# Which expert rank gets no fixed row slots: the last one, or one that is planned with four quarters

**Trace summary.** One profiled execution on the slowest core, in us unless ns is written; L12 is line 12 of the kernel. 1 busy time (PEld: TensorE's weight loads), 2 busy tenths in 40 slices (PEclk: granted clock), 3 DMA queues, 4 the chain that ended last, 5 costly groups with the idle time before them and its releaser, 6 DMA issues.

```text
span 2365.5 us, 34534 instructions
## 1 busy us (share of the span) xinstructions
PE 1993.6 (84%) x14259; PEld 1109.3 (47%) x14260; DVE 880.3 (37%) x1878; ACT 398.5 (17%) x797; POOL 256.1 (11%) x240
## 2 busy tenths in 40 slices
PE   2986968877689999999996749877859999999894
PEld 2464763666554443434342327664644444444342
DVE  1463652427432222222221555353462333333234
ACT  0331322320011111111110013323211111111010
POOL 1120220011111111111111102120110000000000
PEclk9998998999699999999998879888979999999997
DMA  9214141782259999999993812101229999898960
GB/s 261 82 57 147 64 141 54 233 270 105 91 205 420 414 399 370 416 388 398 364 391 146 339 43 72 57 31 53 97 104 395 420 359 411 352 384 334 417 253 33
DMA packets 165876, 565.97 MB, mean 239 GB/s; under 512 B 18568, under 2 KB 101256, under 8 KB 114776
## 3 DMA queue, kind: packets, MB, share of 16 engines
q1 hardware_dynamic: 141488, 497.92, 54.1%
q0 software_dynamic: 18848, 64.20, 7.2%
q10 hardware_dynamic: 5384, 1.64, 0.4%
HBM read 551.00 MB, written 27.36 MB: 245 GB/s over the span
## 4 chain that ended last, share of the span: by engine, by line
PE 69%; DVE 15%; DMA 5%; issue 5%; ACT 3%; POOL 2%; SPq 0%; DVEq 0%; ACTq 0%; POOLq 0%
PE bank L760 66%; DVE U L1615 7%; ACT U L1380 3%; DMA ring<-in_w_mod 2%; POOL rout L596 2%; PE bank L1188 1%; DMA U<-in_moe_w 1%; DVE X L1615 1%; DVE U L2103 1%; PE bank L1032 1%; DMA ring<-in_w_out 1%; DVE U L1765 1%; DVE stats L1624 1%; DVE stats L1625 1%; DMA ring<-in_moe_w 1%
## 5 line engine op out<-in xcount | busy, mean ns | idle before, releaser
L760 PE MATMUL bank<-U 128*128 128x128 bf16 (+9 forms) x5144 | 939.5, 397 | 66.7 <-ACT U L1380 22.6
L760 PEld LDWEIGHTS bank<-U 128*128 128x128 bf16 (+6 forms) x5144 | 424.6, 130 | 383.4 <-issue 292.9
L1380 ACT ACTIVATE U<-bank 128x512 f32<-128x512 f32 (+6 forms) x508 | 244.6, 497 | 1506.4 <-PE bank L760 1305.7
L760 PE MATMUL bank<-ring,U 128*32 128x512 f32 (+3 forms) x1680 | 468.5, 556 | 31.1 <-ACT U L1380 12.2
L760 PE MATMUL bank<-EW,U 128*32 128x512 f32 (+2 forms) x984 | 313.9, 601 | 9.1 <-ACT U L1380 6.5
L760 PEld LDWEIGHTS bank<-ring,U 128*32 128x32 f32 (+2 forms) x1680 | 186.6, 144 | 183.3 <-issue 145.5
L2103 DVE SCALAR_TENSOR_TENSOR U<-bank,idxf,U 128x256 f32<-128x256 f32 x76 | 36.8, 484 | 515.4 <-ACT U L1380 515.4
L760 PE MATMUL bank<-hT,U 128*32 128x512 f32 (+2 forms) x592 | 209.1, 602 | 2.7 <-DVE U L2192 2.7
L1615 DVE TENSOR_TENSOR U<-U,bank 128x512 f32<-128x512 f32 (+1 forms) x224 | 129.0, 579 | 203.0 <-PE bank L760 125.7
L1615 DVE TENSOR_TENSOR U<-U 128x512 f32<-128x512 f32 (+6 forms) x207 | 184.8, 941 | 18.3 <-DMA U<-y_dram 16.9
L760 PE MATMUL bank<-ring,hT 128*128 128x256 f32 (+1 forms) x864 | 183.7, 375 | 0.0
(11 more groups left out here) (199 smaller groups left out, 1273.6 us busy)
## 6 DMA issues: line engine op xcount, KB each, us to landing
U<-in_moe_w SPq DMA_DIRECT2D x150, 1024.0 KB, 15.6
ring<-in_moe_w SPq DMA_DIRECT2D x104, 1024.0 KB, 14.3
EW<-in_moe_w SPq DMA_DIRECT2D x78, 1024.0 KB, 14.1
hT<-in_moe_w SPq DMA_DIRECT2D x52, 1024.0 KB, 13.2
ring<-in_w_mod SPq DMA_DIRECT2D x48, 1024.0 KB, 5.7
ring<-in_w_in SPq DMA_DIRECT2D x22, 1024.0 KB, 6.6
ring<-in_w_out SPq DMA_DIRECT2D x8, 1024.0 KB, 5.4
U<-y_dram POOLq DMA_DIRECT2D x4, 2048.0 KB, 10.0
```

The lines of the kernel that those rows point to most:

```text
L760: return nc.tensor.matmul(o, lhsT, rhs, start=start, stop=stop)
L1380: return nc.scalar.activation(o, i, f, **kw)
```

**Starting point.**

| what | us |
|---|---|
| median of three runs | 2367.61 |
| the profiled execution's own time | 2367.31 |
| its span | 2365.5 |
| PE busy | 1993.6 (84%) |
| VectorE (DVE) busy | 880.3 (37%) |
| ScalarE (ACT) busy | 398.5 (17%) |
| GpSimd (POOL) busy | 256.1 (11%) |

**Computes.**

```python
N_EXPERTS, TOP_K, EXPERT_HIDDEN, D_MODEL = 64, 8, 256, 1024

def moe_ffn(h, router_w, router_bias, w1, w3, w2, sw1, sw3, sw2):
    n_tok, d = h.shape
    scores = jax.nn.sigmoid(jnp.dot(h, router_w).astype(jnp.float32))
    _, top_idx = lax.top_k(scores + router_bias.astype(jnp.float32), TOP_K)
    top_s = jnp.take_along_axis(scores, top_idx, axis=-1)
    top_w = ROUTED_SCALE * top_s / jnp.sum(top_s, axis=-1, keepdims=True)
    ...
    def expert_block(acc, blk):
        idx, wts, e = blk
        xb = h[idx]
        hid = jax.nn.silu(xb @ w1[e]) * (xb @ w3[e])
        out = (hid @ w2[e]).astype(jnp.float32) * wts[:, None]
        return acc.at[idx].add(out), None
    ...
    shared = (jax.nn.silu(h @ sw1) * (h @ sw3)) @ sw2
    return (routed + shared.astype(jnp.float32)).astype(h.dtype)
```

**Change tried.** Only the table changes. In layer 0 rank 17 gets no quarters in place of four, rank 30 two in place of three, rank 50 keeps two, and rank 63 one in place of none. In layer 1 rank 5 gets none in place of four, rank 25 one in place of two, and rank 63 one in place of none. The quarters sum to 176 in place of 180, and to 112 in place of 116: 44 and 28 steps. In both layers 63 ranks have fixed quarters, before and after.

```diff
-CAPS = ((4, 4, 9, 8, 6, 6) + (5,) * 4 + (4,) * 8 + (3,) * 13 + (2,) * 20 + (1,) * 12 + (0,),
-        (4, 8, 6) + (4,) * 3 + (3,) * 9 + (2,) * 11 + (1,) * 37 + (0,))
+CAPS = ((4, 4, 9, 8, 6, 6) + (5,) * 4 + (4,) * 7 + (0,) + (3,) * 12 + (2,) * 21 + (1,) * 13,
+        (4, 8, 6) + (4, 4, 0) + (3,) * 9 + (2,) * 10 + (1,) * 39)
```

**Outcome.** About level: a run takes 0.41% more time than it did.

| | before | after |
|---|---|---|
| median (6 runs each) | 2367.74 us | 2376.60 us |
| lowest to highest | 2364.38 to 2373.08 | 2374.85 to 2383.67 |
| ratio | | 1.0041, 95% interval 1.0023 to 1.0059 |
| span of the profiled execution | 2365.5 us | 2376.8 us |

The kernel became 0.4% slower, with a step less in each layer. The first and the fourth line hold work that the table doesn't touch; they differ by 4.0 and 3.0 us from one execution to the other, and that much is scatter.

The account below looks back on a forecast made before the run. TensorE was taken to pace the fixed steps, whose chain ends last: 13.1 + 17.5 = 30.6 us go, 5 us come back, so 2367.6 - 25.6 = 2342 us, range 2334 to 2353.

Parts of the forecast that it names:

- that the counted loop would still take one turn: Layer 0's loop behind the fixed steps: 46 gathers, 45 steps and one turn, were read as its least count, assumed to stay.
- the two removed steps together: One fixed step leaves each layer's chain, which ends last: 13.1 + 17.5 = 30.6 us were to go.
- this case: Rank 30 of layer 0 or rank 25 of layer 1 overflows; second turn about 31 us, total about 2376; slower 0.10.
- weights loaded in the open: In the overflow case, a second turn was to cost about 31 us, more with its weights loaded in the open.
- The first turn of layer 0, with a full rank: Counted loop's turn moves up to 128 rows through indirect loads and stores instead of a few: about 1 us lost.
- One step of 17.5 us: Layer 1's fixed steps: TensorE sets the pace at 17.5 us a step, and one step goes.
- 1 to 4 us of weight waiting: Layer 1: the same 63 weight sets arrive in less time; a longer wait, less later waits removed, loses 1 to 4 us.
- the longest wait for weights: Layer 1, step of four new ranks (56 to 59) behind one of three: wait grows from some 8 to about 12 us.
- A step of 13.1 us: Layer 0's fixed steps: TensorE sets the pace at 13.1 us whatever ranks a step holds, and one step goes.
- three steps in a row with two new ranks each: Layer 0's fixed steps under the new order: about 1 us lost there.
- A gain of 25.6 us: Whole kernel: 30.6 us from the two removed steps less 5 us given back leaves 25.6 us.

**Why the prediction was wrong.**

The kernel was forecast to be faster, at 2342 us, and became slower: 2376.6 us against 2367.7 us, a ratio of 1.0041 (1.0023 to 1.0059).

- **The step that failed: that the counted loop would still take one turn.** The forecast read 45 steps and one turn in the trace of before and took it that this stays. It didn't. The table also cuts rank 30 of layer 0 from three quarters to two, and this rank has more than 64 tokens; what is over costs a second turn, 30.5 us from gate to gate (1294.99 to 1325.48 us), as much as the two removed steps together were to give (30.6 us). This is the main cause. With that quarter given back and one taken from rank 50, so that the steps stay 44, the ratio to the kernel before went from 1.0041 to 0.9938. With that quarter taken from rank 30 in the kernel before and given to rank 51, so that its 45 steps stay, the time rose from 2361.9 to 2395.2 us. The forecast named this case, with 2376 us, and gave slower a chance of only 0.10. That its number is within 1 us of the measured one is in part luck: it held some 3 us for weights loaded in the open, where the turn took 30.5 us, and it lacked most of what layer 0 lost. Nothing in the profile bore on that chance: one turn is what the loop takes whether the other ranks have room to spare or not, so a count of one is no sign of room.
- **The first turn of layer 0, with a full rank, was put at about 1 us more: not settled.** Rank 17's turn took 31.1 us in the changed kernel and rank 63's had taken 31.2 us. But in the two other kernels in which rank 17 has it, it took 34.6 and 33.1 us, and 30.7 us in the two that leave rank 17 its four quarters.
- **Layer 1: right, in size too.** One step of 17.5 us was to go and 1 to 4 us of weight waiting to come back; 13.6 us went from its fixed steps, so 3.9 us were lost. The forecast put the longest wait for weights at about 12 us; TensorE waited 12.7 us ahead of the step with four new ranks. That step took 32.6 us, and the two late steps of before, 26.0 and 21.4 us, were gone. With layer 1's row of the table alone the kernel took 2347.0 us against 2361.9 us.
- **Layer 0: mis-sized, the second miss.** A step of 13.1 us was to go and about 1 us to be lost to three steps in a row with two new ranks each. Its fixed steps shrank by 5.4 us, so 7.7 us were lost: two steps came late, by 1.5 and 5.4 us, and the second of them is the last of those three. The place was right and the size was not. That the bytes are the reason shows with half of w2 left out, for all experts but the first five: no late step, and 563.1 us for 43 intervals where the same table with all bytes took 572.1 us. The forecast had no row for its 1 us, and TensorE waited for no weights there before; but that was no sign of room. The rows are the stretch around the later late step in the kernel before, the same in the kernel after, and the first 58 us of fixed steps in the kernel after (us, busy time of each engine, granted clock, DMA share, GB/s):

```profile
1042.00:1101.00 59.00, 55.45 (x336) 23.48 (x335) 15.00 (x42) 9.22 (x19) 9.05 (x9) 1.00 0.99 403
...
1046.00:1105.00 59.00, 52.59 (x315) 21.07 (x315) 12.52 (x34) 7.85 (x16) 8.10 (x8) 0.97 0.98 400
...
693.00:751.00 58.00, 54.15 (x361) 23.62 (x358) 14.92 (x41) 9.05 (x19) 9.10 (x9) 1.00 1.02 420
```

The Trainium skill, page "DMA: Bandwidth & Descriptors", section "Bandwidth", has 425 GB/s measured for transfers of 16 MB with one core streaming, and a ceiling of 435 GB/s. By that rule 420 GB/s is nearly all there is, and the traces agree: cut into stretches of 58 or 59 us, the fixed steps of both kernels moved at most 421 GB/s. The same section says that the HBM side, about 358 GB/s for a core, binds transfers from HBM, and gives that figure for two cores of a pair that stream at once. This kernel runs on one core; it moved 420 GB/s over 58 us, and the measurement decides.

- **The sum.** A gain of 25.6 us was forecast; the second turn took 30.5 us of it, and layer 0 lost 6.7 us more than was put down. That makes a loss of 11.6 us; the two spans differ by 11.3 us.
- **With the second turn away, 13.5 us were gained of the 25.6 us forecast.** They are layer 1's: with one turn in each layer, the kernels with and without layer 0's new row took 2348.5 and 2347.0 us. In the traces of the two, layer 0's fixed steps are 4.0 us shorter and the turn 4.0 us longer with the new row. In the chains of the two, the gather of that turn took 8.3 us and not 6.3, and the down projection just before it 5.3 us and not 3.7, with a granted clock of 0.89 where the other has 1.00 from 1255 to 1270 us. Whether this comes with the new row or with this one execution is open: the changed kernel, with nearly the same order of steps, had 1.00 there and a gather of 7.0 us.

**What to carry to other kernels.**

Where a loop with a run-time count stands behind a fixed schedule, its count goes up by whole turns as capacities fall: a trace in which it takes its least count says nothing about how near the next turn is. Before capacities are cut, get the counts themselves, and give back the one quarter that tips it. And a step taken out of a chain is worth its full length only if what is streamed beside it has room: look at the DMA share of that stretch, not at the absence of waits.

**What was not expected of the hardware.**

The weight stream is tighter in layer 0 than the list of waits says: TensorE waited for no DMA in the 576 us of fixed steps in the kernel before, and one step less of 13.1 us, with the order that comes with it, already brought waits of 5.1 us and two late steps. No run tells the missing step and the new order apart.

A turn of the counted loop costs more than twice a fixed step of 13.1 us, though it does the work of one step at most. Behind the fixed steps of layer 0 it took 30.2 to 31.2 us where it serves at most 32 rows and 31.1 to 34.6 us where it serves rank 17, which has over 64. Its parts follow one another, and the gather alone took 7.0 us in the first turn and 7.8 us in the second of the same execution. The granted clock falls too: in the kernel before it averages 0.61 from 1270 to 1285 us, inside the turn, where TensorE is busy for 1.92 of 15 us, and 1.00 from 1255 to 1270 us, where it is busy for 13.07 us.
